# Placing the fp32r operands of a decoder trunk 64 bytes apart modulo 256

### What is the reference?

```python
def token_mixer(x, ...):
    h = x @ w_in
    ...
    merged = gates[:, :, 0] * (branches[0] @ w_branch[0])
    for bi in range(1, N_BRANCH):
        merged = merged + gates[:, :, bi] * (branches[bi] @ w_branch[bi])
    return merged @ w_out

def run_block(args):
    e, tok, wt = args
    xb = x_pad[tok]
    hb = jax.nn.silu(xb @ w1[e]) * (xb @ w3[e])
    return (hb @ w2[e]) * wt[:, None]
```

### What does the change do?

Buffers are rounded up to 32 bytes and no longer to 128, and five places are moved. With X the rest of `xs_hi` modulo 256: the weight slots, and in them `whi`, `wlo` and `raw`, begin at X+64; `br_hi`/`br_lo` at X; `pick` at X-64, with a row of 256 elements for each tile in place of 224, so that both tiles have that rest; `y_hi`/`y_lo` at X+64; `pick_t` and the buffers behind it, `m_ht` among them, at X+128. So the stationary operand lies at the moving one's rest plus 64 in `chunk_rows`, `gather`, `add` and `down_half`, and at that rest minus 64 in `tall` and `out_piece`. `xg` against the expert weights stays at a distance of 0. No instruction, shape or wait differs.

```diff
--- before.py
+++ after.py
@@ -125,17 +125,18 @@
           sh_w1, sh_w3, sh_w2, ln2_g, ln2_b, out):
     with ExitStack() as ctx:
 
-        place = [(nc.sbuf_base + 127) // 128 * 128]
+        place = [(nc.sbuf_base + 31) // 32 * 32]
 
         def at(name, shape, dt, offset):
             return nc.alloc_sbuf_tensor_at(name, [P] + shape, dt, offset=offset)
 
         def keep(name, shape, dt=F32):
             t = at(name, shape, dt, place[0])
-            place[0] += (int(np.prod(shape)) * 4 + 127) // 128 * 128
+            place[0] += (int(np.prod(shape)) * 4 + 31) // 32 * 32
             return t
 
         x_tok = keep("x_tok", [T, D])
+        X_REST = place[0] % 256
         xs_hi = keep("xs_hi", [KD, S], R32)
         xs_lo = keep("xs_lo", [KD, S], R32)
         tab = keep("tab", [TAB_KEPT])
@@ -152,8 +153,12 @@
         eps = keep("eps", [2])
         rounds_i = keep("rounds_i", [1], I32)
 
+        def skip_to(rest):
+            place[0] += (rest - place[0]) % 256
+
         UNIT = H * S * 4
         slot_at, slots = [], []
+        skip_to(X_REST + 64)
         for i in range(SLOTS):
             slot_at.append(place[0])
             slots.append(keep(f"weights{i}", [2, 2, KD * FE]))
@@ -199,6 +204,7 @@
         pool_b = at("pool_b", [H, S], F32, place[0] - UNIT)
         merged = keep("merged", [4, 2 * S])
         one_a2 = at("one_a2", [H, S], F32, place[0] - 2 * UNIT)
+        skip_to(X_REST)
         br_hi = keep("br_hi", [2, KB, S], R32)
         br_lo = keep("br_lo", [2, KB, S], R32)
         tmp1 = keep("tmp1", [2 * S])
@@ -213,7 +219,7 @@
         place[0] = r3
         y2_hi = at("y2_hi", [4, 512], R32, slot_at[0])
         y2_lo = at("y2_lo", [4, 512], R32, slot_at[0] + 2 * UNIT)
-        pick_t2 = at("pick_t2", [2, S], R32, slot_at[0] + 4 * UNIT)
+        pick_t2 = at("pick_t2", [2, S], R32, slot_at[0] + 4 * UNIT + 64)
         xt = at("xt", [KD, S], F32, place[0])
         xg = keep("xg", [KD, QUAD, SPAN])
         y_place = place[0]
@@ -221,8 +227,10 @@
         y_lo = keep("y_lo", [4, 512], R32)
         shared_h = at("shared_h", [2, S], F32, y_place)
         shw2 = at("shw2", [2, D], F32, y_place + 2 * UNIT)
-        pick = keep("pick", [T, QUAD, CAP], R32)
+        skip_to(X_REST - 64)
+        pick = keep("pick", [T, S], R32)[:, :, 0:QUAD * CAP].rearrange("p t (e c) -> p t e c", c=CAP)
         pick_w = keep("pick_w", [T, QUAD, SPAN])
+        skip_to(y_place + 64)
         pick_t = keep("pick_t", [2, S], R32)
         m_sg = keep("m_sg", [2, 2 * P])
         m_t = keep("m_t", [2, 2 * P])
```

### What does the profiler show before the change?

The page is one execution under the profiler, slowest core; times in us unless marked ns, Lnnn a source line. Parts: engine busy times, 40 slices in busy tenths (PEclk is TensorE's granted clock), DMA queues, the critical chain, the costliest instruction groups (busy, mean ns, idle before and its releaser), DMA issues.

```text
span 1465.2 us, 22881 instructions
## 1 busy us (share of the span) xinstructions
PE 1442.4 (98%) x8733; PEld 943.2 (64%) x8733; DVE 593.5 (41%) x973; ACT 418.2 (29%) x614; POOL 275.7 (19%) x214
## 2 busy tenths in 40 slices
PE   9999999999999999999999999999999999999997
PEld 8999998444544454455499999984454445444543
DVE  5867347222232223223358773472222222322234
ACT  4375453111121122112243754531112111211121
POOL 5654442000000000000066544410000000000000
PEclk9999999999999999999999999999999999999999
DMA  8566775899999999999766667668999999999994
GB/s 289 190 208 219 241 238 206 345 405 420 421 422 422 422 422 421 422 422 420 280 220 219 216 199 249 200 255 344 422 421 421 422 422 422 422 422 422 420 421 180
DMA packets 131636, 496.57 MB, mean 339 GB/s; under 512 B 6129, under 2 KB 74986, under 8 KB 81898
## 3 DMA queue, kind: packets, MB, share of 16 engines
q1 hardware_dynamic: 131544, 495.60, 85.9%
q10 hardware_dynamic: 18, 0.01, 0.0%
HBM read 494.53 MB, written 1.05 MB: 338 GB/s over the span
## 4 chain that ended last, share of the span: by engine, by line
PE 84%; issue 7%; POOL 5%; DVE 3%; POOLq 0%; ACT 0%; DVEq 0%
PE bank L781 30%; PE bank L791 15%; PE bank L815 8%; PE bank L763 8%; PE bank L491 6%; PE bank L493 6%; PE bank L492 6%; POOL wlo L343 2%; PE bank L747 1%; PE bank L801 1%; PE bank L806 1%; POOL pooled L1155 1%; POOL lam_t L1112 0%; POOL lam_t L1111 0%; DVE x_tok L1287 0%
## 5 line engine op out<-in xcount | busy, mean ns | idle before, releaser
L781 PE MATMUL bank<-weights,xg 128*64 128x512 f32 x2048 | 445.0, 593 | 0.0
L781 PEld LDWEIGHTS bank<-weights,xg 128*64 128x64 f32 x2048 | 146.9, 137 | 291.5 <-issue 291.2
L791 PE MATMUL bank<-weights,m_ht 128*64 128x512 f32 x1024 | 227.2, 596 | 0.7 <-ACT m_ht L1046 0.7
L491 PE MATMUL bank<-xs_hi,wlo 128*128 128x256 f32 x768 | 219.6, 286 | 8.3 <-DVE wlo L343 4.8
L492 PE MATMUL bank<-xs_lo,whi 128*128 128x256 f32 x768 | 218.2, 284 | 0.0
L493 PE MATMUL bank<-xs_hi,whi 128*128 128x256 f32 x768 | 218.1, 284 | 0.0
L343 POOL TENSOR_TENSOR wlo<-raw,whi 128x1024 fp32r<-128x1024 f32 x70 | 174.8, 2499 | 190.1 <-ACT whi L890 187.0
L890 ACT ACTIVATE whi<-raw 128x1024 fp32r<-128x1024 f32 x144 | 150.5, 1060 | 174.4 <-PE bank L493 135.2
L1189 POOL TENSOR_TENSOR pick_w<-pick,weight 128x224 f32<-128x224 f32 x64 | 34.5, 560 | 848.9 <-PE bank L806 832.2
L1617 DVE TENSOR_TENSOR m_t<-bank,m_sg 128x256 f32<-128x256 f32 x64 | 27.2, 425 | 356.2 <-ACT m_sg L1042 356.2
L1612 DVE SCALAR_TENSOR_TENSOR y_lo<-bank,slot_gate,y_hi 128x512 fp32r<-128x512 f32 x128 | 96.1, 751 | 165.8 <-ACT y_hi L1050 165.8
(11 more groups left out here) (246 smaller groups left out, 1639.9 us busy)
## 6 DMA issues: line engine op xcount, KB each, us to landing
weights<-in_exp_w_dram SPq DMA_DIRECT2D x192, 2048.0 KB, 18.4
raw<-in_w_in_dram SPq DMA_DIRECT2D x104, 512.0 KB, 4.7
raw<-in_w_branch_dram SPq DMA_DIRECT2D x24, 512.0 KB, 4.1
raw<-in_w_out_dram SPq DMA_DIRECT2D x16, 512.0 KB, 3.8
shw<-in_sh_w_dram SPq DMA_DIRECT2D x6, 1024.0 KB, 5.2
lnp<-in_ln_g_dram SPq DMA_DIRECT2D x4, 512.0 KB, 7.6
lnp<-in_ln_b_dram SPq DMA_DIRECT2D x4, 512.0 KB, 9.1
tab<-in_tables_dram SPq DMA_DIRECT2D x2, 766.0 KB, 7.2
```

The lines of the kernel that those rows point to most:

```text
L491: nc.tensor.matmul(o, a_lo, b_hi, start=start, stop=False, skip_group_check=True)
L781: mm = nc.tensor.matmul(bank[UP_BANK[X]][64 * e:64 * e + 64, :], xg[:, k, 2 * X + e], slots[n % SLOTS][:, :, e, k * FE:(k + 1) * FE], star ...
L791: mm = nc.tensor.matmul(bank[Y_BANK[i]][64 * e:64 * e + 64, :], m_ht[:, X, j, 64 * e:64 * e + 64], slots[n % SLOTS][:, X, e, j * D + half ...
```

### What were the times without the change?

| | before |
|---|---|
| median time, us | 1465.45 |
| time of the profiled execution, us | 1466.98 |
| span of the profile, us | 1465.2 |
| PE busy | 1442.4 us, 98% |
| PE weight load busy | 943.2 us, 64% |
| DVE / ACT / POOL busy | 593.5 / 418.2 / 275.7 us |
| DMA | 496.57 MB, mean 339 GB/s |
| granted TensorE clock, mean | 0.997 |

### What was predicted before the run?

TensorE was taken to bound the mixers, and TensorE and the DMA together the experts. The sum was 1465.45 - 20.5 (mixer products) - 3 (experts) = 1442 us, with a range of 1408 to 1468 us.

### Faster or slower?

Change in run time: -0.56%.

The changed kernel takes 1457.89 us (median of five, 1456.29 to 1461.17) against 1465.45 us: a ratio of 0.9944, 95% interval 0.9926 to 0.9961, or some 8 us faster. The profiled execution took 1461.17 us, its span is 1459.4 us (before: 1465.2). Its executions spread over 4.9 us, and the profiled one is the slowest of them, so the trace has 5.8 us of gain to account for.

What follows compares the result with a forecast made beforehand.

Steps and rivals of the forecast that it cites:

- The direction and its reason: Whole kernel: faster by over 0.2% with chance 0.57, by altering how a stationary load meets the moving stream in buffer memory.
- the term of 6.7 ns for each of 3,070 products: Mixers: 6.7 ns saved on each of some 3,070 products of about 256 columns, 20.5 us in all.
- half of the excess would go: Mixers: likeliest case, half of the 13.3 ns over 106.7 goes; all gone would give about 1420 us, none 1465 us.
- nearly all of it would lie on the path: Mixers: nearly all 20.5 us shortens the kernel, as only 8.3 us idle stands before the group awaiting split weights.
- 3 us of gain forecast: Experts: 9 us from 1024 gather products and some 4 us from the add's 512, mostly turning into waiting; 3 us counted.
- half of their 18 ns would go: Experts' gather: products of 224 columns take 112 ns against 93.3; half the excess going would give 9 us over 1024.
- the DMA at 422 GB/s would swallow a gain: Experts: weights already come at the DMA's full 422 GB/s, so most of the gain turns into waiting for weights.

### Why was the prediction right in direction and wrong in size?

- **The direction and its reason held.** The forecast took a part of each 256-column product's 13.3 ns over the 106.7 of 256 columns at 2.4 GHz to hang on the distance between the two operands (the stationary one's address less the moving one's, modulo 256). It does: with nothing but this distance changed in the mixers, the products went from 120 to 113.3 or 117.8 ns at a distance of 64, and to 118.7 (or stayed at 120.0) at 128, and the kernel took 1462.07 us with the weights at -64 and 1464.96 with them at 128; with every buffer moved by 64 bytes and the distances kept, they stayed at 120.0 and the kernel at 1466.91 us, where the kernel before took 1467.01 beside it. **The main cause of the gain, from 1465.45 to 1457.89 us, is that distance in the mixers' products**: their mean time from start to start fell from 119.95 to 115.87 ns in the profiled execution. The span fell by 5.8 us: the stretch up to the first gather gave 6.4 and the second mixer 0.9, while the experts took 1.5 back. With the mixers' part of the change alone the kernel took 1458.13 us, the same gain within its spread. What in the chip makes the distance matter stays open.
- **The step that failed is the term of 6.7 ns for each of 3,070 products.** The count was right. The 6.7 ns came of a guess that half of the excess would go, and it is by coincidence the gain at the better of two values (120 - 113.3); the other gives 2.2 ns. Which of the two an unbroken stream of products gets is settled when TensorE restarts after a pause, and is held until the next pause. One execution of the changed kernel had 113.3 in the 648 products of the first layer's longest stream and 117.8 in the second layer's, another one 117.8 in both, and with the mixers' part alone one had 113.3 in both. With one small product put in ahead of eight of the nine chunks of 72 products that make up this stream, the 18 chunks of the two layers alternated between the two values without an exception. The mean gain was 4.1 ns in the profiled execution (12.3 us over 3,015 pairs) and 3.1 in the second one, where 6.7 ns and 20.5 us were forecast. That is most of what lies between the 1442 us forecast and the 1457.89 measured.
- **That nearly all of it would lie on the path missed too.** Of those 12.3 us, 0.8 went back in the products of 512 columns with w_out (227.0 to 231.1 ns, 192 of them). The times from one start to the next that are over 0.3 us, between the first and the last split product of a mixer, grew from 8.3 to 12.1 us in the two together: a faster TensorE waits longer for the split weights, as the growth from 8.3 to 11.3 us of idle time ahead of the first group of split products on the page also shows. 12.3 - 0.8 - 3.8 = 7.7 us, beside the 7.8 us by which the two mixers became shorter between these products.
- **The experts: 3 us of gain forecast, 1.5 us of loss measured.** The gather's 1,024 products stayed at 111.6 ns when the distance went from 0 and 128 to 64, so the guess that half of their 18 ns would go was wrong for them altogether. The add's 512 products became slower, 229.9 to 232.9 ns, or 3.0 x 512 = 1.5 us, which is what the two expert stages grew by. With the experts' buffers put back, both stages had their old length again. So a loss on TensorE went one for one into the time there: a group of four experts has 16 add products, 16 x 3.0 = 48 ns, and went from 29.07 to 29.12 us. The forecast's reason, that the DMA at 422 GB/s would swallow a gain, was not put to the test, since there was no gain to swallow.
- **A rule by which nothing would have changed.** The Trainium skill, "TensorE: Matmul & The Clock Gate", in the section "Step-by-step: what each phase is for", says of the weights' and the stream's ways of reading that "Loading the next tile's weights doesn't steal SBUF read bandwidth from the running matmul". By that sentence the distance would not matter and the time would have stayed at 1465 us. The measurement differs: the distance between the two operands alone was worth 2.2 or 6.6 ns of a 120 ns product at 64 bytes. Whether it is a shared way into the buffer memory that does it, no run here shows.

### What carries over to other kernels?

Where products of one shape follow each other in a little more time than columns divided by clock, the relative address of the two operands is worth a try, one shape at a time: for the fp32r products here, 64 bytes helped at 256 columns, did nothing at 224 and cost 1 to 3% at 512. Move only the pairs that gain; here the kernel would keep the mixers' part and put the add's buffers back. Judge such a change by the times between starts in each unbroken stream and by several executions: those of the changed kernel lay between 1456.29 and 1463.26 us, so that against the 1465.5 of before one alone can show 9 us of gain or 2.

### What did the runs show of the hardware that was not expected?

- A stream of fp32r products of 128 stationary and 256 moving columns has, at a distance of 64 or -64 bytes, two steady values, 113.3 and 117.8 ns, and keeps one for as long as it isn't interrupted, over 648 products and 76 us in one case. At a distance of 0 it was 120.0 in every stream of both kernels that had it. At the full clock of 2.4 GHz these are 272, 283 and 288 cycles for 256 columns.
- A restart after one inserted product of 128 columns turned one value into the other in 16 of 16 cases. Some of the kernel's own streams had the same value in every profiled execution at 64 or -64 (one of 216 products was at 117.8 ns each time) and others did not. What state of the chip is carried over such a pause stays open, and with it how to make every stream take the better value. That would be 6.6 ns for each of 3,015 pairs, an estimate of 20 us, less what the wait for the split weights takes back.
- The 512-column products of the same kind were best at a distance of 0: 227.0 ns with w_out, against 228.9 to 233.4 at 64 either way. For the add the distance isn't all: left at a distance of 0, its mean was 229.9 ns in three layouts, but 229.1 with the weight slots at -64 and 230.8 with them at 128. What moved it by 1 ns was not looked into.
